# A hybrid-attention decoder step: the order of the prompt's and the samples' compression, and who loads the first pages

## The diff under test

The samples are compressed in steps 1 to 8 and the prompt in step 9. In the projection's last chunk SyncE's queue loads most of the first sample's pages, and GpSimd's queue the rest (two of the eight row slots in half of the pages) at the start of the stage. The position rows are two more columns (per group) of the first sample's products, in place of the separate bias products. The constants and the retention state are asked for ahead of the second sample's pages; the state lies in other buffers and is worked on in four parts. In each step two of the turns of value rows go between the turns of keys, and the product that spreads the block importance comes one group of 8 products (16 matmul records) later.

```diff
-    m.XT = b(2048).rearrange("p (j g c) -> p j g c", j=8, g=2)
+    m.XT = b(16 * XCOLS).rearrange("p (j g c) -> p j g c", j=8, g=2)
...
-    m.S0, m.S2, m.rsq = scores[:, 0:4096], sel, sel[:, 0:1024]
+    m.S2 = m.mixT[:, 0:4, 0:SEQ]
...
-                if n == NI - 5:
-                    for k in range(NRAW):
-                        wait(sp, f"slot_out{k}", 16 * stored_before(NI + (k - NI) % NRAW))
+                if n == NI - NT:
+                    sp.dma_start(m.pages[0:1, :], io.table).then_inc(s["pages_in"], 16)
+                if n == NI - NT + 2:
+                    sp.wait_ge(s["pages_in"], 16)
                     sp.wait_ge(s["aw_lo"], KT * NCH)
-                    load_prompt_rows(sp, s, m, io)
+                    load_first_pages(sp, s, m, io, 0)
...
-STEPS_B = range(NB_SEQ + 3)
-SEQS_B = range(NB_SEQ + 1)
+STEPS_B = range(1, NB_SEQ + 3)
+SEQS_B = range(1, NB_SEQ + 2)
+EARLY = 6
 
 
 def load_prompt_rows(sp, s, m, io):
 
     sp.dma_start(m.pool[:, 0:HCH * 256].rearrange("p (t n) -> p t n", t=HCH),
-                 io.kvp.rearrange("(c t) n -> c t n", t=HCH)[:, :, 0:256]).then_inc(s["cmp_early"], 16)
-
-
-def chunks_of(q):
-    return (SEQ if q == 0 else PAST) // CH
+                 io.kvp.rearrange("(c t) n -> c t n", t=HCH)[:, :, 0:256]).then_inc(s["cmp_in"], 16)
+
+
+def load_first_pages(sp, s, m, io, late):
+
+
+    lo, hi = ((0, EARLY), (EARLY, HCH))[late]
+    for x in range(NPG // 2 if late else 0, NPG):
+        page = sp.value_load(m.pages[0:1, x:x + 1], min_val=0, max_val=NPOOL - 1)
+        half, at = divmod(x, NPG // 2)
+        a, b = (lo, hi) if half else (0, HCH)
+        dst = m.pool[16 * at:16 * at + 16, 2048 * half + 256 * a:2048 * half + 256 * b]
+        sp.dma_start(dst.rearrange("p (t n) -> p t n", n=256),
+                     io.pool[bass.ds(page, 1), :, a:b, 0:256].rearrange("a c t n -> (a c) t n")
+                     ).then_inc(s["cmp_late" if late else "cmp_early"], 16)
+
+
+def seq_of(step):
+
+    return step % (NB_SEQ + 1)
+
+
+def chunks_of(step):
+    return (SEQ if seq_of(step) == 0 else PAST) // CH
...
+        keys = [("s", a, i) for i in range(5)] if 1 <= a <= NB_SEQ else []
+        value_rows = [("v", step, i) for i in range(4)] if step in SEQS_B else []
+        if keys and value_rows:
+            uses += keys[:3] + value_rows[:1] + keys[3:4] + value_rows[1:2] + keys[4:] + value_rows[2:]
+        else:
+            uses += keys + value_rows
...
+            with nc.allow_non_contiguous_dma(reason="the 32 x 64 position rows, turned"):
+                for kv in range(2):
+                    sp.dma_start(m.posT[kv], io.pos[kv]).then_inc(s["b_pos_in"], 16)
...
             def load_blocks(q):
 
+                if q > NB_SEQ + 1:
+                    return
                 if q > NB_SEQ:
+                    sp.wait_ge(s["b_grouped"], 2 * (q - 1))
+                    load_prompt_rows(sp, s, m, io)
                     return
                 page_of.pop(q - 3, None)
                 page_of[q] = [sp.value_load(m.pages[0:1, x:x + 1], min_val=0, max_val=NPOOL - 1)
                               for x in range(NPG * (q - 1), NPG * q)]
-                sp.wait_ge(s["b_grouped"], 2 * q)
-                pages(q, m.cmpb, 0, 256, "cmp_in")
-
+                wait(sp, "b_grouped", 2 * (q - 1))
+                if q > 1:
+                    pages(q, m.cmpb, 0, 256, "cmp_in")
+
+            sp.dma_start(m.cst, io.const[:, N_LATE:]).then_inc(s["const_in"], 16)
+            sp.dma_start(S0, io.state_in).then_inc(s["r_state_in"], 16)
+            load_blocks(2)
+            load_blocks(1)
             for step in STEPS_B:
-                if step == 0:
-                    load_blocks(1)
-                    sp.dma_start(S0, io.state_in).then_inc(s["r_state_in"], 16)
-                    sp.dma_start(m.cst, io.const[:, N_LATE:]).then_inc(s["const_in"], 16)
-                elif step == 1:
+                if step == 2:
                     retention_out()
...
-            pool.wait_ge(s["cmp_early"], 16)
-            for q in range(NB_SEQ + 3):
-                if q == 1:
-                    pool.wait_ge(s["pages_in"], 16)
-                if q == 2:
-                    pool.wait_ge(s["b_kc_kept"], 1)
-                    nb = chunks_of(0) - 1
-                    rest_to_lo(pool, m.kcbP[:, :, 1, 0:nb], m.kcb[0].rearrange("p (g n) -> p g n", g=2)[:, :, 0:nb],
-                               m.kcbP[:, :, 0, 0:nb]).then_inc(s["b_kcp_lo"], 1)
-                if q >= 3:
-                    load_values(q - 2)
-                n = CH if q else HCH
-                for kv in range(2 if q <= NB_SEQ else 0):
-                    if q:
-                        pool.wait_ge(s["cmp_in"], 16 * NPG * q)
-                        pool.wait_ge(s["b_turned"], TURN_AT["kv"[kv], q - 1, 3] + 1)
+            load_first_pages(pool, s, m, io, 1)
+            pool.wait_ge(s["cmp_early"], 16 * NPG)
+            pool.wait_ge(s["cmp_late"], 16 * (NPG // 2))
+            for step in STEPS_B:
+                if step >= 3:
+                    load_values(step - 2)
+                n = CH if seq_of(step) else HCH
+                for kv in range(2 if step in SEQS_B else 0):
+                    if step > 1:
+                        pool.wait_ge(s["cmp_in"], 16 * (NPG * (step - 1) if seq_of(step) else NPG * (NB_SEQ - 1) + 1))
+                        pool.wait_ge(s["b_turned"], TURN_AT["kv"[kv], step - 1, 3] + 1)
                     pool.tensor_copy(m.cmpg[:, kv, :, 0:n, :],
                                      m.cmpb.rearrange("p h t n -> p (h t) n")[:, 0:n, P * kv:P * kv + P]
                                      .rearrange("p t (g d) -> p g t d", g=2)).then_inc(s["b_grouped"], 1)
 
+            pool.wait_ge(s["b_kc_kept"], NB_SEQ + 1)
+            nb = chunks_of(NB_SEQ + 1) - 1
+            rest_to_lo(pool, m.kcbP[:, :, 1, 0:nb], m.kcb[0].rearrange("p (g n) -> p g n", g=2)[:, :, 0:nb],
+                       m.kcbP[:, :, 0, 0:nb]).then_inc(s["b_kcp_lo"], 1)
...
-            def position_bias(kv):
-
-                pe.wait_ge(s[f"b_w_in{kv}"], 48 if kv else 128)
-                for k in range(16):
-                    last = pe.matmul(m.banks[0:1, 4, 0:256], m.posT[kv][:, k:k + 1], m.w1[kv][:, k, :],
-                                     start=(k == 0), stop=(k == 15))
-                last.then_inc(s["b_bias"], 1)
...
-                if q == 0 and kv:
-                    pe.wait_ge(s["b_w_in1"], 48)
+            def compress(step, kv):
+                cols = block_cols(step)
+                if not (kv and 1 <= step - 1):
+                    turn_rows(step, kv, 0)
+                    turn_rows(step, kv, 1)
+                if kv == 0 and step > 1:
+                    compressed(step - 1)
+                done = 2 * (step - 1) + kv
+                if step == 1 and kv:
+                    pe.wait_ge(s["b_w_in1"], 32)
                 wait(pe, "b_gelu", 2 * done)
                 for i in range(4):
                     if i in (1, 2):
-                        turn_rows(q, kv, i + 1)
+                        turn_rows(step, kv, i + 1)
                     if done == 0 and i % 2 == 0:
-                        pe.wait_ge(s["b_w_in0" if i else "b_w_first"], 128 if i else 64)
-                    pe.wait_ge(s["b_kept_act"], kept_by(TURN_AT["kv"[kv], q, i] + 1, False))
+                        pe.wait_ge(s["b_w_in0" if i else "b_w_first"], 112 if i else 64)
+                    pe.wait_ge(s["b_kept_act"], kept_by(TURN_AT["kv"[kv], step, i] + 1, False))
                     for k in (i, 4 + i, 8 + i, 12 + i):
                         for mt in range(2):
-                            last = pe.matmul(m.banks[:, 2 + mt, 0:2 * nb], m.w1[kv][:, k, P * mt:P * mt + P],
-                                             m.XT[:, k % 8, :, k // 8:k // 8 + nb], start=(k == 0), stop=(k == 15))
-                    if i == 0 and kv == 1 and 1 <= q - 1:
-                        if 1 <= q - 2:
-                            turn_output(q - 2)
-                        importance(q - 1)
+                            last = pe.matmul(m.banks[:, 2 + mt, 0:2 * cols], m.w1[kv][:, k, P * mt:P * mt + P],
+                                             m.XT[:, k % 8, :, k // 8:k // 8 + cols], start=(k == 0), stop=(k == 15))
+                    if i == 0 and kv == 1 and 1 <= step - 2:
+                        turn_output(step - 2)
+                    if i == 1 and kv == 1 and 1 <= step - 1:
+                        importance(step - 1)
                 last.then_inc(s["b_hidden"], 1)
-                if q == 0:
-                    position_bias(kv)
-                    pe.wait_ge(s["b_bias_kept"], kv + 1)
...
                 turn_keys(q, 2)
+                if q + 1 in SEQS_B:
+                    turn_rows(q + 1, 1, 0)
                 turn_keys(q, 3)
-                pe.wait_ge(s["b_kc_kept"], q + 1)
+                if q + 1 in SEQS_B:
+                    turn_rows(q + 1, 1, 1)
```

(114 more changed lines are left out.)

40 lines of the change are left out of this document (9 added, 31 removed).

## What the kernel has to compute

```python
def compress(rows, pos_emb, w1, w2):
    L = rows.shape[0]
    nb = (L - CMP_BLK) // CMP_STRIDE + 1
    idx = np.arange(nb)[:, None] * CMP_STRIDE + np.arange(CMP_BLK)[None, :]
    blk = rows[idx] + pos_emb[None, :, None, :]
    blk = blk.transpose(0, 2, 1, 3).reshape(nb, KV_GROUPS, CMP_BLK * HEAD_DIM)
    return jax.nn.gelu(blk @ w1) @ w2

def nsa_sample_seq(q, gt, rows, win_cat, pages, pool, q_pos, w_pos, cw):
    pk, w1k, w2k, pv, w1v, w2v = cw
    past = pool[pages]
    past = past.reshape((-1,) + past.shape[2:])
    full = jnp.concatenate([past, rows], axis=0)
    kcb = compress(full[:, 0], pk, w1k, w2k)
    vcb = compress(full[:, 1], pv, w1v, w2v)
    cover = block_cover(full.shape[0])
    return nsa_queries(q, gt, q_pos, kcb, vcb, cover, full[:, 2], full[:, 3], win_cat[:, 0], win_cat[:, 1], w_pos)
```

## The kernel as it stood

| what | value |
|---|---|
| median of 3 runs | 2057.57 us (2057.17 to 2060.01) |
| profiled execution | 2063.09 us, span 2061.4 us |
| busy, whole span | PE 91%, DVE 52%, ACT 36%, POOL 34% |
| 441 to 491 us (prompt's compression) | PE busy 34.97 of 50 us, PEclk 0.84, DMA share 0.77 |
| 530 to 848 us (steps 2 to 8) | PE busy 290.43 of 318 us, PEclk 0.98, DMA share 0.80 |
| 848 to 902 us (last two steps) | PE busy 24.90 of 54 us, PEclk 0.69, DMA share 0.50 |
| a cache page issued by GpSimd's queue (64 KB) | 530 ns to issue, 5.9 us to landing |
| a cache page of 128 KB issued by SyncE's queue | 5.3 us to landing; 16 of them issued in 12.97 us |

### Its profile

How to read it: one execution, slowest core, us unless ns; L and a number is a source line. 1 busy time by engine, 2 the same in 40 slices (tenths; PEclk the granted TensorE clock), 3 DMA queues, 4 the chain that set the end, 5 groups by cost and what they waited for, 6 DMA issues and landing times. The chain is left out here.

```text
span 2061.4 us, 33795 instructions
## 1 busy us (share of the span) xinstructions
PE 1872.5 (91%) x12653; PEld 1655.5 (80%) x12653; DVE 1065.3 (52%) x1856; ACT 743.5 (36%) x1497; POOL 707.6 (34%) x724
## 2 busy tenths in 40 slices
PE   6999989977999999769899989799999999999996
PEld 4777767856777777557778868699999999999995
DVE  5644543564354454567777843544444344443446
ACT  4311112212233443357677843432222332223322
POOL 0111111211232222354446732354444443445440
PEclk9999989988999999879999989899999999999998
DMA  6131102147789884660000032120112202121123
GB/s 183 30 110 42 42 17 100 62 119 120 111 112 120 104 104 52 103 118 12 11 11 22 2 103 89 38 81 27 57 42 62 61 25 60 42 62 58 26 92 124
DMA packets 157028, 141.98 MB, mean 69 GB/s; under 512 B 16633, under 2 KB 138186, under 8 KB 156546
## 3 DMA queue, kind: packets, MB, share of 16 engines
q1 hardware_dynamic: 152770, 131.43, 28.0%
q0 software_dynamic: 4096, 8.40, 3.0%
HBM read 124.27 MB, written 19.69 MB: 70 GB/s over the span
## 5 line engine op out<-in xcount | busy, mean ns | idle before, releaser
L2118 PE MATMUL banks<-halves 128*128 128x258 f32 (+2 forms) x5760 | 703.9, 285 | 16.2 <-DVE core L2367 9.8
L2118 PEld LDWEIGHTS banks<-halves 128*128 128x128 f32 x5760 | 698.3, 190 | 20.4 <-issue 13.9
L446 POOL TENSOR_TENSOR halves<-core,halves 128x512 fp32r<-128x512 f32 (+3 forms) x239 | 355.5, 1497 | 459.0 <-ACT halves L442 459.0
L437 PE MATMUL banks<-hidden 128*128 128x512 f32 (+1 forms) x1344 | 312.1, 389 | 10.1 <-DVE hidden L446 10.1
L442 ACT ACTIVATE halves<-core 128x512 fp32r<-128x512 f32 (+2 forms) x253 | 173.2, 700 | 385.3 <-PE banks L2118 333.7
L437 PEld LDWEIGHTS banks<-hidden 128*128 128x128 f32 x1344 | 243.2, 194 | 56.2 <-issue 11.0
L1166 PE MATMUL banks<-arena,blocks 128*128 128x254 f32 (+1 forms) x1152 | 253.1, 378 | 8.2 <-DMA blocks<-in_cmp_w_k 4.1
L1166 PEld LDWEIGHTS banks<-arena,blocks 128*128 128x128 f32 x1152 | 213.4, 198 | 38.9 <-issue 7.9
L1743 POOL TENSOR_SCALAR arena<-arena,kept 128x64 f32<-128x64 f32 (+8 forms) x192 | 123.2, 653 | 129.4 <-DVE arena L1795 127.6
L2379 DVE TENSOR_TENSOR core<-banks,core 128x516 f32<-128x516 f32 x144 | 99.1, 693 | 81.0 <-PE banks L2118 81.0
L1062 POOL DMA_DIRECT2D arena<-in_cache_kv x128 | 67.9, 530 | 206.6 <-PE banks L1210 180.5
(11 more groups left out here) (240 smaller groups left out, 2178.7 us busy)
## 6 DMA issues: line engine op xcount, KB each, us to landing
core<-in_cache_kv SPq DMA_DIRECT2D x128, 128.0 KB, 5.3
core<-in_w_gate SPq DMA_DIRECT2D x22, 512.0 KB, 4.1
core<-in_w_up SPq DMA_DIRECT2D x22, 512.0 KB, 5.3
core<-in_w_down SPq DMA_DIRECT2D x22, 512.0 KB, 4.5
core<-in_x_prompt SPq DMA_DIRECT2D x16, 512.0 KB, 3.3
arena<-in_cache_kv SPq DMA_DIRECT2D x128, 64.0 KB, 6.3
arena<-in_cache_kv POOLq DMA_DIRECT2D x128, 64.0 KB, 5.9
retention<-in_w_in SPq DMA_DIRECT2D x16, 448.0 KB, 6.2
```

The source lines that it names most:

```text
L437: done = pe.matmul(out, left[a], right[b], start=(first and i == 0), stop=(last and i == 2))
L446: return engine.tensor_tensor(lo, x, hi.bitcast(F32), ALU.subtract)
L2118: done = pe.matmul(out, w[a], x[b], start=(first and n == 0), stop=(last and n == 2), skip_group_check=True)
```

## Expected

TensorE was taken to bound the sequences' stage (busy 290 of 318 us in steps 2 to 8). Front 35 + middle 14 - end 9 = 40 us saved, so 2057.6 becomes about 2017 us, between 2004 and 2035 us.

## Measured

The kernel now needs 1.7% less time.

The kernel after takes 2022.76 us (2022.27 to 2026.12), the kernel before 2058.32 us over all its runs (2057.17 to 2060.01): 35.6 us less, a ratio of 0.983 with a 95% interval of 0.9813 to 0.9847. The profiled executions took 2022.27 us (span 2020.6) and 2063.09 us (span 2061.4). Their spans lie 40.8 us apart, 5 us more than the medians, as the profiled execution of the kernel before lies 4.8 us above its median.

A forecast was written before the change was run, and what follows sets the result against it.

The forecast's parts named there:

- The front: Start of the sequences' stage, first sample first: first turn at about 455 us, step 2 near 495 us, 35 us saved.
- The middle: Steps 2 to 8: importance product one group later, its 15.1 us wait for VectorE gone, 13 to 15 us saved.
- the mixed turns: In the middle of the stage: turns of value rows set between turns of keys save about 1 us.
- The end: End of the stage: the prompt's two halves come back, 25 us, of which 16 us is absorbed; net cost 9 us.
- the absorption of the 8.4 us wait: End of the stage: prompt's work stands where TensorE waits 6.3 and 8.4 us for VectorE, clock 0.69; 16 us absorbed.
- The way in which it might have become slower: Projection's page issues (13 us) delay SyncE's query stores, retention and attention come late: 2065 us; chance of slower 0.03.

## Afterwards

### Why the prediction was right, and where its terms were off

The change made the kernel 35.6 us faster (2058.3 to 2022.8 us) where 40 us was forecast, 2017 us within 2004 to 2035. Two causes carry it: the first sample's pages are loaded before the stage needs them, and the product that spreads the block importance no longer waits. The new order of the sequences by itself is not one of them. That the sum came so near is partly luck, as the middle gave 4.7 us more than its term and the end cost 4.4 us more than its own.

**The front: 35 us forecast, 33.8 us measured.** Before, the stage began with the prompt's compression and with products for a bias, and the first sample was taken at 490.6 us; now at 458.2 us. The forecast put the first turn at 455 us from the issue and landing times of pages, some 2 us more than its terms add up to. The eight issues on GpSimd's queue took 1.18 us each and not 0.53, since the loading of a page number stands between two of them, and the first turn was 3.2 us late. Half of that came back: the first sample took 38.3 us up to step 2 where the forecast's terms give 39.9 us. The forecast counted the 49 us ahead of the first sample as the prompt's and the bias's work, and took no note of the wait at their end. The runs showed what paced the front:

- Before, TensorE waited 7.3 us at the end of the prompt's and bias work for the first sample's rows, whose pages SyncE's queue asked for only at 469.5 us, behind the weights. With the bias products folded away in the kernel before, and the two small loads of the position rows moved ahead of the weights for it, the wait became 13.6 us, and the kernel gained 7 us (ratio 0.9965, 0.9952 to 0.9978). Of the 8.0 us up to step 2, 4.0 came with the place of the two loads in the queue: moved ahead of the weights alone they brought step 2 4.0 us sooner, though that run's time doesn't differ from before (0.9991, 0.9975 to 1.0007). Of the other 4.0, 1.9 stand where the bias products had been; the rest stands at a wait that hangs on when the retention's inputs land, and its cause isn't shown.
- With the order of the change kept, but the pages asked for at the stage's start behind the weights, TensorE stood idle for 45.8 us and the kernel took 2047.8 us, 25.0 us more than with the change; the first turn came 24.2 us later. So the early loading of the pages is the main cause at the front. The first sample's rows take the place in memory that the prompt's rows had; no run loaded them early with the prompt still first.
- Once the rows are there, the work on TensorE counts: the 2 x 16 bias products put back in the kernel after cost 13.7 us (step 2 came 14.4 us later).
- The order of the sequences brought no gain without the early pages. That same kernel with the late pages took 6.4 us more than the kernel before with only the importance product moved (2041.4 us).

**The middle: 14 us (and 1 us by the mixed turns) forecast, 18.7 us measured.** The product that spreads the block importance waited 15.1 us in seven steps for VectorE. One group of products later that wait is zero, as forecast. With this edit alone the kernel before fell to 2041.4 us, 17.7 us less, and its seven steps to 300.8 us from 317.9 us. That is as much as half of the whole gain, for one product moved. The term was too small because the forecast left out the clock. TensorE's busy time over the seven steps also fell, from 290.2 to 286.0 us for the same work, and the granted clock rose from 0.98 to 1.00. Before, three of seven stretches of one step each stood at 0.96; after, all stood at 1.00. The chip grants TensorE 1.2 or 2.4 GHz, and the three stretches are those in which slow products followed the wait: behind waits of 2.7 to 3.0 us the next 16 products of 254 columns took 5.3, 4.8 and 5.0 us at a mean clock of 0.68 to 0.74. Behind one more wait of 2.7 us and behind the three of 1.2 to 1.3 us they took 3.6 us. The Trainium skill ("TensorE: Matmul & The Clock Gate", Part 1: The HAM clock gate) says that the throttled rate is the default and that activity releases it; the trace agrees in direction, with products of 254 columns at 385 ns before and 377 ns after. The mixed turns, priced at 1 us, left the wait on the turn banks at 9.8 us in total, before and after; no run tried them alone, and by the traces at most 1.6 us can be theirs.

**The end: 9 us forecast, 13.4 us measured.** The forecast priced the prompt's return at 25 us and let idle time and a better clock absorb 16 us of it. TensorE's busy time grew by only 16.4 us, but its idle time fell by only 3.0 us (28.9 to 25.9 us). The step that failed is the absorption of the 8.4 us wait ahead of the last sample's values: it stayed, 8.0 us long, while another wait of 6.3 us did fall to 3.3 us. The prompt's products did fill the time in which VectorE ranks the blocks. But TensorE turns the retention's rows behind them, until 840.3 us, and ScalarE copies these rows and then rounds the attention's keys (3.9 us) before it takes the last exponentials. VectorE had their maximum ready at 837.9 us, and ScalarE began them at 844.2 us; before, ScalarE had begun them as soon as the maximum was there. So from the importance product to the last values it took 22.1 us in place of 16.3 us. With the key roundings moved behind the exponentials, that wait fell to 4.2 us in one execution, but the attention began at most 1.1 us sooner in the stage, as GpSimd's low halves, which start from the same roundings, then ended the stage. The change and two runs that left its end alone spread over 1.3 us in this stretch (65.6 to 66.9 us), so that even the 1.1 us aren't shown to be a gain.

**The way in which it might have become slower** was named as SyncE's queue holding up the query stores by its page issues, and the retention coming late. The issues took 18.95 us in the projection and the seven stores behind them ran together from 422.4 to 436.3 us, but the stage began at 440.1 us as before (440.6), and TensorE waited 0.5 us for ScalarE ahead of the second sample. Both had room.

By the Trainium skill ("DMA: Bandwidth & Descriptors", Issuing engines are not separate DMA queues), issuing from a second engine saves only the time to initiate a transfer. By that rule the second queue saves issue time at most; the trace has SyncE's queue busy with the weights until 453 us while GpSimd's issues ran from 441.7 to 450.5 us. No run took the second queue away by itself.

What stays open: two executions of the new order (with the pages late, and with the keys after the exponentials) needed 307 us for steps 2 to 8 in place of 299 us, at a clock of 0.98, each with one wait of 4.2 or 3.2 us for GpSimd's regrouping. Behind it 16 products of 254 columns took 5.6 and 6.1 us in place of 3.6. The run with the importance product later had a wait of 3.0 us too, with 3.65 us for the 16 products behind it, and kept 1.00. Why that wait comes in some executions wasn't followed up, nor why one wait of some 3 us is followed by slow products and another isn't.

### What to carry to other kernels

Before removing or reordering work at the front of a stage, look at what ends the last wait there: 14 us of products filled the time up to a late load, and cost their full time once the load was early. A short wait that returns every step can be worth more than its own length, as slow products may follow it; moving one product behind the next independent group won 17.7 us. Idle time at the end of a stage absorbs new work only if the chain that ends the wait doesn't hang on something that stands behind the new work. Here ScalarE's copies did, and the wait moved along with them.

### What the runs showed of the hardware

- Two loads of 8 KB whose rows are read turned (not contiguous), in the middle of SyncE's queue: the issue behind the second took 6.47 us. With both at the head of the queue the same issue took 0.63 to 0.91 us, and the page issues began 5.5 to 5.7 us earlier in the stage.
- Sixteen page issues took 12.97 us when the page numbers had been loaded before, and 18.95 or 21.35 us with a load of the number between two issues. Loading them before isn't free either: SyncE's queue then issued nothing for 9.3 us, so that numbers and issues took 22.3 us together, against 22.7 us in the kernel with the pages late. On GpSimd's queue an issue took 1.18 us with a number loaded between, for a quarter of a page's rows, in place of 0.61 us for 64 KB.
- A wait of 4.75 us in one trace was followed by 16 products of 254 columns in 5.79 us (granted clock 0.63 over them), where after a wait of 0.63 us the same 16 took 3.66 us (clock 1.00): the lower clock added 2.1 us to the wait.
